# Moving a softmax multiply from VectorE to GpSimd, and 32 bias loads from SyncE's stream to ScalarE's, in one attention stage

## The diff under test

GpSimd multiplies both halves of a step's probabilities; VectorE keeps the reciprocal alone, and the semaphore dv_ready goes. The loads of bias groups 2 and 3 are issued by ScalarE at the beginning of the attention stage (behind its copies of the value projection), not by SyncE behind the output weights.

```diff
@@ TensorE, near_attention
                         for m in range(2):
-                            ready = pn_ready if m else dv_ready
-                            pe.wait_ge(ready, seen.more(ready))
+                            pe.wait_ge(pn_ready, seen.more(pn_ready))
@@ ScalarE, first_layer
                 else:
+                    for c in (2, 3):
+                        for dst, src in bias_rows(c):
+                            nc.scalar.dma_start(dst, src).then_inc(bias_late[c - 2], 16)
                     near_attention(("att", i))
@@ VectorE, near_attention
                         dve.wait_ge(p_ready, seen.more(p_ready, 2))
-                        u = (s - 1) % 3
-                        v.reciprocal(rr[:, u, :], rs[:, u, :]).then_inc(rr_ready, 1)
-                        dve.wait_ge(rr_ready, seen.more(rr_ready))
-                        v.tensor_scalar(Pb[:, 2 * u, :], Pb[:, 2 * u, :], rr[:, u, 0:1], None, ALU.mult).then_inc(dv_ready, 1)
+                        v.reciprocal(rr[:, (s - 1) % 3, :], rs[:, (s - 1) % 3, :]).then_inc(rr_ready, 1)
@@ GpSimd
             for s in range(len(NEAR_STEPS)):
                 pool.wait_ge(rr_ready, s + 1)
-                p = Pb[:, s % 3 * 2 + 1, :]
-                nc.gpsimd.tensor_scalar(p, p, rr[:, s % 3, 1:2], None, ALU.mult).then_inc(pn_ready, 1)
+                for m in range(2):
+                    p = Pb[:, s % 3 * 2 + m, :]
+                    nc.gpsimd.tensor_scalar(p, p, rr[:, s % 3, m:m + 1], None, ALU.mult).then_inc(pn_ready, 1)
@@ SyncE
                     sp.dma_start(slot[rows, t0:t0 + m, c0:c0 + n], src).then_inc(w_ready[i % RING], 16)
-                if i in late_bias:
-                    sp.wait_ge(a_full, A.nth((("v", 1, 3), 3)))
-                    for c in (2, 3):
-                        for dst, src in bias_rows(c):
-                            sp.dma_start(dst, src).then_inc(bias_late[c - 2], 16)
```

More of the change, by code:

```diff
@@ L434, in program @@
         rr_ready = sem("rr_ready")
-        dv_ready = sem("dv_ready")
         p_ready = sem("p_ready")
@@ L498, in first_weights @@
             by_columns(I["a_w_o" if i == 0 else "b_w_o"][0], 0, D)
-            if i == 1:
-                late_bias.append(len(blocks))
             n = CHUNK * P
@@ L550, in second_weights @@
             ffn_weights(I["ffn2_w_gu_2"][l], I["ffn2_w_down_2"][l])
-        late_bias = []
         for i in range(DEPTH):
```

## The program it belongs to

```python
def neighbourhood_mixer(h_lat, h_ctx, p, need_ctx):
    ...
    def row_block(args):
        q_row, r, r0 = args
        ...
        s_loc = jnp.einsum('bqhd,brkhd->bhqrk', q_row, k_band).astype(jnp.float32) * ATTN_SCALE
        row_off = r0 + jnp.arange(kr) - r + NA_ROWS_MAX - 1
        bias = rpb[:, row_off][:, :, col_bias_idx].transpose(0, 2, 1, 3)
        s_loc = jnp.where(col_in[None, None, :, None, :], s_loc + bias[None].astype(jnp.float32), -jnp.inf)
        s_ctx = jnp.einsum('bqhd,bkhd->bhqk', q_row, k_c).astype(jnp.float32) * ATTN_SCALE
        s_all = jnp.concatenate([s_loc.reshape(B, NA_HEADS, GRID_W, n_loc), s_ctx], axis=-1)
        prob = jax.nn.softmax(s_all, axis=-1).astype(v_band.dtype)
        p_loc = prob[..., :n_loc].reshape(B, NA_HEADS, GRID_W, kr, GRID_W)
        o = (jnp.einsum('bhqrk,brkhd->bqhd', p_loc, v_band)
             + jnp.einsum('bhqk,bkhd->bqhd', prob[..., n_loc:], v_c))
        ...
```

## Baseline

| | |
|---|---|
| time, median of 3 | 2885.45 us (2884.77 to 2892.61) |
| the profiled execution: its time, its span | 2884.77 us, 2882.9 us |
| TensorE matmul busy, share of the span | 2700.4 us, 94% |
| VectorE | 1728.7 us, 60% |
| ScalarE | 1284.5 us, 45% |
| GpSimd | 128.6 us, 4% |
| stretch 970 to 1004 us: TensorE / VectorE / ScalarE / GpSimd busy | 22.58 / 18.99 / 16.36 / 17.11 us of 34.00, granted TensorE clock 0.75 |
| stretch 1004 to 1036 us: the same | 30.31 / 25.93 / 24.47 / 22.55 us of 32.00, granted clock 1.00 |

### Its profile

The page is one execution under the profiler, slowest core; times in us unless marked ns, Lnnn a source line. Parts: engine busy times, 40 slices in busy tenths (PEclk is TensorE's granted clock), DMA queues, the critical chain, the costliest instruction groups (busy, mean ns, idle before and its releaser), DMA issues.

```text
span 2882.9 us, 45579 instructions
## 1 busy us (share of the span) xinstructions
PE 2700.4 (94%) x18789; PEld 2406.9 (83%) x18789; DVE 1728.7 (60%) x3256; ACT 1284.5 (45%) x2348; POOL 128.6 (4%) x146
## 2 busy tenths in 40 slices
PE   5998889999989889999989989999999999899998
PEld 4776467888867679999989779899999997698998
DVE  4554765544566466676554766676565547666764
ACT  3544544232245454454443445554444434445543
POOL 1000000000040320000000011000000000110000
PEclk9999889999989899999999999999999999999999
DMA  7555432232252324556554314365665543144654
GB/s 243 191 175 161 146 116 74 89 102 97 93 103 88 88 76 161 166 171 183 168 158 143 111 58 147 118 172 167 189 186 165 171 138 115 58 142 126 167 167 121
DMA packets 511518, 397.09 MB, mean 138 GB/s; under 512 B 21848, under 2 KB 487008, under 8 KB 511184
## 3 DMA queue, kind: packets, MB, share of 16 engines
q1 hardware_dynamic: 508512, 387.10, 44.3%
q0 software_dynamic: 2080, 3.53, 0.9%
q10 hardware_dynamic: 720, 3.54, 0.3%
HBM read 393.08 MB, written 1.05 MB: 137 GB/s over the span
## 4 chain that ended last, share of the span: by engine, by line
PE 83%; DVE 9%; ACT 4%; issue 1%; POOL 1%; DMA 1%; SPq 0%; DVEq 0%; ACTq 0%
PE pv L688 42%; PE pa L688 30%; PE pv L653 5%; PE pa L653 3%; DVE Wl L1685 2%; ACT Wh L1245 1%; PE pa L800 1%; PE pa L658 1%; DMA ring<-in_w_mod_dram 1%; ACT Pb L1331 1%; DVE Lb L1823 1%; POOL BIG L2256 0%; POOL Pb L2240 0%; DVE TMP L1778 0%; DVE TMP L1756 0%
## 5 line engine op out<-in xcount | busy, mean ns | idle before, releaser
L1685 DVE TENSOR_TENSOR Wl<-ring,Wh 128x1024 fp32r<-128x1024 f32 (+3 forms) x688 | 767.6, 1157 | 350.5 <-ACT Wh L1245 348.3
L1245 ACT ACTIVATE Wh<-ring 128x1024 fp32r<-128x1024 f32 (+3 forms) x688 | 647.3, 990 | 507.7 <-PE pv L688 504.8
L688 PE MATMUL pa<-HTl,Wh 128*128 128x256 f32 (+1 forms) x1648 | 541.3, 328 | 43.9 <-DVE HTl L1763 26.7
L688 PE MATMUL pv<-HTl,Wh 128*128 128x256 f32 (+1 forms) x1872 | 547.1, 292 | 8.3 <-DVE XT L1803 2.3
L688 PE MATMUL pv<-HTh,Wl 128*128 128x256 f32 (+1 forms) x1872 | 538.3, 288 | 0.0
L688 PE MATMUL pv<-HTh,Wh 128*128 128x256 f32 (+1 forms) x1872 | 538.0, 287 | 0.0
L688 PE MATMUL pa<-HTh,Wl 128*128 128x256 f32 (+1 forms) x1648 | 525.1, 319 | 0.0
L688 PE MATMUL pa<-HTh,Wh 128*128 128x256 f32 (+1 forms) x1648 | 524.7, 318 | 0.0
L688 PEld LDWEIGHTS pa<-HTl,Wh 128*128 128x128 f32 x1648 | 325.6, 198 | 76.6 <-issue 40.9
L688 PEld LDWEIGHTS pv<-HTl,Wh 128*128 128x128 f32 x1872 | 360.4, 192 | 21.3 <-issue 7.5
L688 PEld LDWEIGHTS pv<-HTh,Wl 128*128 128x128 f32 x1872 | 360.7, 193 | 3.2 <-issue 0.5
(11 more groups left out here) (223 smaller groups left out, 4056.0 us busy)
## 6 DMA issues: line engine op xcount, KB each, us to landing
ring<-in_ffn_w_gu_dram SPq DMA_DIRECT2D x176, 512.0 KB, 5.1
ring<-in_w_mlp_dram SPq DMA_DIRECT2D x64, 1024.0 KB, 5.3
ring<-in_w_in_dram SPq DMA_DIRECT2D x54, 1024.0 KB, 5.2
ring<-in_w_mod_dram SPq DMA_DIRECT2D x48, 1024.0 KB, 5.7
ring<-in_ffn_w_down_dram SPq DMA_DIRECT2D x64, 704.0 KB, 4.6
ring<-in_a_w_qkv_dram SPq DMA_DIRECT2D x12, 1024.0 KB, 5.3
ring<-in_b_w_qkv_dram SPq DMA_DIRECT2D x12, 1024.0 KB, 5.2
ring<-in_w_out_dram SPq DMA_DIRECT2D x8, 1024.0 KB, 5.0
```

The source lines that it names most:

```text
L688: m = nc.tensor.matmul(o, lhsT=x, rhs=y, start=first and j == 0, stop=last and j == 2)
L1245: ins = nc.scalar.activation(Wh[rows, p % SPLIT, a:b], ring[rows, i % RING, a:b], ACT.Copy)
L1685: ins = v.tensor_tensor(Wl[rows, p % SPLIT, a:b], ring[rows, i % RING, a:b], Wh[rows, p % SPLIT, a:b].bitcast(F32), ALU.subtract)
```

## Forecast, written ahead of the run

The prediction took the attention stage to be bound by GpSimd's work and the two-step loop through its multiply. It summed 75 - 60 + 18, less about 2 us, to 31 us later: 2916 us, range 2903 to 2930.

## On the chip

Slower: a run takes 0.98% more time than it did.

The changed kernel takes 2915.76 us (median of 4, 2914.16 to 2916.96) against 2885.11 us (median of 4) of the kernel before: a ratio of 1.0098, 95% interval 1.0087 to 1.011. It is slower. The profiled execution took 2914.32 us and has a span of 2912.5 us.

A forecast was written before the change was run, and what follows sets the result against it.

The forecast's parts named there:

- GpSimd's multiply lies in the loop that sets the step: Second layer's neighbourhood attention: GpSimd's multiply is in the 3.34 us-a-step loop; removing VectorE's, beside it, gives nothing by itself.
- ScalarE issues the loads before its first exponential: Start of the attention stage: 32 issues take an estimated 21 us on ScalarE; GpSimd starts near 993, 18 us late.
- GpSimd's wait for the bias goes away: Attention stage: GpSimd's 8.76 us wait disappears because loads land while ScalarE still issues; contained in the old 60 us.
- The stretch of 16 steps takes 75 us: Attention's multiplies: eight steps of 5.1 us (41 us), eight of 4.3 us (34 us), against 60 us before.
- The sum, 31 us later: Whole attention stage: 75 - 60 + 18, less about 2 us for the last turn, ends 31 us later.
- The rival, unchanged time: Attention stage: free ScalarE issues and 1.56 us GpSimd multiplies give the same end within 2 us, 2887 us; chance 0.03 within 0.3%.

## Afterwards

### Why the prediction was right in the time and wrong in one term

The kernel became slower by 30.65 us (2885.11 to 2915.76 us). The main cause is the attention stage, which grew by 22.3 us for two reasons, the larger of them GpSimd's second multiply in each step. With only the second multiply the stage grew by 13.1 us and the kernel took 2903.99 us; with only the move of the loads into ScalarE's stream the stage grew by 7.0 us and the kernel took 2895.20 us (both beside 2887.62 us of the kernel before). The prediction said 2916 us. Point by point:

- **GpSimd's multiply lies in the loop that sets the step; VectorE's does not.** Right. In the first eight steps after the change the chain of waits runs from GpSimd instruction to GpSimd instruction, 4.46 us a step, and from then on round the loop of multiply, transposes, matmuls and score work, 7.91 us for two steps against 6.68 us.
- **ScalarE issues the loads before its first exponential, and GpSimd starts about 18 us late for it.** Right. GpSimd's first multiply stands 24.4 us behind the value copy and not 7.4 us, 17.0 us late, and with half of the loads in ScalarE's stream the first exponential came 10.1 us earlier. An issue holds ScalarE for about 0.67 us, and 32 of them are some 21 us in which the softmax waits. The Trainium skill (DMA: Bandwidth & Descriptors, "Issuing engines are not separate DMA queues") says that spreading transfers over engines saves only the issuing time, "which is usually small relative to the DMA itself". The trace agrees that the landing gains nothing (median 3.9 us from ScalarE, 3.7 us from SyncE); the issue was small against one landing, but 32 in a row on an engine that the stage waits for were not.
- **GpSimd's wait for the bias goes away.** Right. It was 8.76 us before and is absent after. With the loads moved alone the stretch from the first to the last multiply fell from 59.7 to 49.3 us, so 10.4 us came back of the 17.5 us by which the first multiply stood later there.
- **The stretch of 16 steps takes 75 us.** Wrong: 65.5 us. The mis-sized term is the multiply. The prediction took 1.85 us for each, as in most steps before, and held that taking away VectorE's multiply gives nothing by itself. It gives GpSimd 0.3 us a multiply: the 1.85 us were the price of VectorE's multiply starting beside it. Without it all 32 multiplies took 1.55 to 1.57 us; with a VectorE multiply into a scratch tile put in at the same place, the multiply beside it took 1.86 us again. So the first eight steps had 4.46 us, not 5.1, and the last eight 3.96 us, not 4.3: together some 8 us less, with one wait of 1.37 us against it. The rest of the 9.5 us is the last step, which the 75 us counted whole; in its sum the prediction took about 2 us off for that. The Trainium skill (SBUF — State Buffer, "Who interferes with whom") has `tensor_scalar` on VectorE among the operations that can take the port pair shared with GpSimd, the one that starts second being blocked. The trace agrees in kind and not in size: the GpSimd multiply that starts 0.06 us behind VectorE's of 0.49 us, with 0.43 us of that left, takes 0.30 us longer.
- **The sum, 31 us later.** The stage gave 22.3 us, some 9 us less than the 31 us predicted for it. The time still met the prediction because the profiled execution also lost 2.8 us ahead of the stage and 4.5 us behind it, where the granted clock was 0.93 against 1.00 over 75 us: 22.3 + 2.8 + 4.5 = 29.6 us between the two spans. Neither of these two was in the prediction, and neither is shown to come of the change. That 2916 us lay within 0.3 us of the measured time was luck: with the stage alone it would have been 2885.45 + 22.3 = 2907.8 us, 8 us below the forecast and still within its range of 2903 to 2930 us. Against 15 later executions of the kernel before (2887.62 us) the changed kernel is 28.1 us slower.
- **The rival, unchanged time if the issues cost ScalarE nothing and the multiply kept 1.56 us.** Half of it came true, the 1.56 us. The issues were not free: ScalarE's first exponential had 20.33 us of issue time ahead of it.

Open: whether the 4.5 us behind the stage belong to the change. In all six traces (the kernel before, the changed one and four variants) TensorE pauses about 3 us at the same place, 75 to 100 us behind the stage. Its granted clock fell after it in the two traces in which both multiplies ran on GpSimd and all 32 loads were ScalarE's (stage ends at 1065 and 1066 us), and not in the four others (1040 to 1057 us). Differences of that size also come without the change: from the table load to the end all kernels run the same streams, and this part took 1595.9 us in the trace with the loads alone and 1599.6 us in the kernel before and in the changed kernel. Nor do the times decide it: 29 executions of the changed kernel range from 2909.70 to 2918.17 us, those of the kernel before from 2880.79 to 2893.74 us. A kernel with the same end of the stage by other means was not tried. The 2.8 us ahead of the stage do not come with the change: with the dead VectorE multiply added, which leaves everything ahead of the stage as it is in the changed kernel, the value copy stood at 967.61 us against 967.46 us in the kernel before.

### What to carry to other kernels

A transfer's issue is an instruction of the engine that issues it: before moving a burst of loads to another engine, multiply their number by the issue time in the trace and look at what that engine's next instruction releases; here 32 issues of 0.67 us stood in front of the first exponential. Before moving work from VectorE to GpSimd, compare the same shape on both in the trace (0.49 us against 1.56 us here) and see whether the receiving engine is in the loop that sets the step. And take an operation's duration from rows in which its neighbours are as they will be after the change: the fastest of the rows, 1.56 us, was the right one, not the median of 1.85 us.

### What the runs showed of the hardware that was not expected

GpSimd's multiply of 128x512 f32 takes 1.55 to 1.58 us in all 96 instances of the three kernels in which VectorE does not multiply in this stage, whatever else VectorE runs there. It takes 1.85 to 1.86 us when VectorE's `tensor_scalar` of 0.49 us starts 0.06 us ahead of it, on the same tile or on another (2.01 us once, where a second of VectorE's multiplies fell into it). The 1.85 us were known from the trace before; that they come of VectorE's multiply, and of nothing else in VectorE's stream of this stage, was not. It goes both ways, and it needs no shared tile: VectorE's multiply took up to 0.97 us where it started while GpSimd was at work, and 0.58 us beside two mask additions on tiles of their own, which took 1.59 us instead of 1.40.
